# Two rings of split weights whose four slots are 16 bytes longer each

## The diff under test

Both rings of split weights get slots of UNIT + 4 words. Every access still goes to columns 0 to 2047 of a slot. `raw` is as before; it is allocated first, and the tensors behind the two rings lie 64 (w_lo) and 128 bytes (all others) further on.

```diff
         raw = sb("raw", [P, RING, UNIT])
-        w_hi = sb("w_hi", [P, RING, UNIT], F32R)
-        w_lo = sb("w_lo", [P, RING, UNIT], F32R)
+        w_hi = sb("w_hi", [P, RING, UNIT + 4], F32R)
+        w_lo = sb("w_lo", [P, RING, UNIT + 4], F32R)
```

## The program it belongs to

```python
def swiglu(h, w_gate, w_up, w_down):
    return (jax.nn.silu(h @ w_gate) * (h @ w_up)) @ w_down

def first_block(x, ...):
    for i in range(DEPTH):                                  # 2
        x = x + 0.5 * swiglu(rms_norm(x, norm_w[i, 0]), ffn_w_gate[i, 0], ffn_w_up[i, 0], ffn_w_down[i, 0])
        h = rms_norm(x, norm_w[i, 1])
        if i % N_MIXERS == 0:
            x = x + mamba2_mixer(h, ...)                    # h @ w_in: 1024 x 6176; ... @ w_out: 2048 x 1024
        else:
            x = x + mla_mixer(h, positions, ...)
        x = x + 0.5 * swiglu(rms_norm(x, norm_w[i, 2]), ffn_w_gate[i, 1], ffn_w_up[i, 1], ffn_w_down[i, 1])
    return x                                                # D_MODEL 1024, D_FF 2816
# second_block: x + short_conv(norm(x)), then x + stick_breaking(norm(x)), then a last norm
```

## Baseline

| | |
|---|---|
| time, median of 3 | 1477.36 us |
| span of the profiled execution | 1475.0 us |
| mean granted TensorE clock | 0.941 |
| TensorE matmul busy | 1363.4 us (92%), 6990 matmuls |
| weight loads busy | 1154.6 us (78%) |
| VectorE busy | 796.7 us (54%) |
| ScalarE busy | 679.2 us (46%) |
| DMA engines busy, all queues | 46% |
| ScalarE, w_hi from raw, 207 times | 385.4 us, mean 1900 ns |
| VectorE, w_lo from raw and w_hi, 207 times | 467.1 us, mean 2284 ns |
| matmuls with weights moving (xT or hT loaded) | 3 x 914 and 3 x 448 |
| matmuls with weights loaded (xT or hT moving) | 3 x 544 and 3 x 64 |

### Profiler output for the unedited kernel

The page is one execution under the profiler, slowest core; times in us unless marked ns, Lnnn a source line. Parts: engine busy times, 40 slices in busy tenths (PEclk is TensorE's granted clock), DMA queues, the critical chain, the costliest instruction groups (busy, mean ns, idle before and its releaser), DMA issues.

```text
span 1475.0 us, 18335 instructions
## 1 busy us (share of the span) xinstructions
PE 1363.4 (92%) x6990; PEld 1154.6 (78%) x6990; DVE 796.7 (54%) x933; ACT 679.2 (46%) x905; POOL 120.8 (8%) x183
## 2 busy tenths in 40 slices
PE   6999979999889999999999987688999998998877
PEld 5888859997668888888888865477888887997865
DVE  4555544787665555545545445744545534665552
ACT  5455344755454544435445355333645434334451
POOL 2000001058420000000000010200000000000000
PEclk9999988999899999999999998567999998999989
DMA  8664533542227465654565533002465563654301
GB/s 264 208 191 172 187 130 114 173 144 86 86 86 226 148 196 171 211 188 143 189 194 203 176 117 116 27 0 91 152 199 186 200 194 92 179 195 141 115 1 44
DMA packets 179662, 218.78 MB, mean 148 GB/s; under 512 B 8489, under 2 KB 132718, under 8 KB 179598
## 3 DMA queue, kind: packets, MB, share of 16 engines
q1 hardware_dynamic: 179374, 217.75, 45.4%
q0 software_dynamic: 224, 0.15, 0.1%
HBM read 216.82 MB, written 1.05 MB: 148 GB/s over the span
## 4 chain that ended last, share of the span: by engine, by line
PE 84%; DVE 8%; ACT 4%; issue 2%; DMA 0%; POOL 0%; SPq 0%; POOLq 0%; ACTq 0%; DVEq 0%
PE acc L535 25%; PE acc L537 25%; PE acc L536 25%; PE tr L552 3%; DVE w_lo L1420 2%; PE aux L867 1%; PE acc L851 1%; ACT xT_hi L1028 1%; ACT w_hi L1020 1%; DVE E L1569 1%; PE tr L750 1%; DVE conv L1611 1%; DVE xT_lo L1429 1%; ACT junk L1050 0%; DMA raw<-in_ffn_w_up 0%
## 5 line engine op out<-in xcount | busy, mean ns | idle before, releaser
L1420 DVE TENSOR_TENSOR w_lo<-raw,w_hi 128x2048 fp32r<-128x2048 f32 x207 | 467.1, 2284 | 231.5 <-ACT w_hi L1020 231.5
L1020 ACT ACTIVATE w_hi<-raw 128x2048 fp32r<-128x2048 f32 x207 | 385.4, 1900 | 164.8 <-PE acc L537 156.0
L535 PE MATMUL acc<-w_hi,xT_hi 128*128 128x512 f32 (+2 forms) x914 | 364.8, 399 | 24.6 <-DVE xT_lo L1429 12.9
L537 PE MATMUL acc<-w_hi,xT_lo 128*128 128x512 f32 (+2 forms) x914 | 358.5, 392 | 0.0
L536 PE MATMUL acc<-w_lo,xT_hi 128*128 128x512 f32 (+2 forms) x914 | 358.4, 392 | 0.0
L535 PEld LDWEIGHTS acc<-w_hi,xT_hi 128*128 128x128 f32 x914 | 177.3, 194 | 62.6 <-DVE xT_lo L1429 10.9
L537 PEld LDWEIGHTS acc<-w_hi,xT_lo 128*128 128x128 f32 x914 | 176.6, 193 | 36.1
L536 PEld LDWEIGHTS acc<-w_lo,xT_hi 128*128 128x128 f32 x914 | 177.4, 194 | 34.1
L535 PE MATMUL acc<-w_hi,hT_hi 128*128 128x512 f32 x448 | 178.5, 399 | 0.3 <-DVE y_sb L1811 0.3
L536 PE MATMUL acc<-w_lo,hT_hi 128*128 128x512 f32 x448 | 177.2, 396 | 0.0
L537 PE MATMUL acc<-w_hi,hT_lo 128*128 128x512 f32 x448 | 177.1, 395 | 0.0
(11 more groups left out here) (266 smaller groups left out, 1278.2 us busy)
## 6 DMA issues: line engine op xcount, KB each, us to landing
raw<-in_ffn_w_gate SPq DMA_DIRECT2D x88, 512.0 KB, 4.4
raw<-in_ffn_w_up SPq DMA_DIRECT2D x88, 512.0 KB, 5.5
raw<-in_ffn_w_down SPq DMA_DIRECT2D x88, 512.0 KB, 4.6
raw<-in_ssm_w_in SPq DMA_DIRECT2D x48, 512.0 KB, 4.6
raw<-in_w_in_a SPq DMA_DIRECT2D x64, 256.0 KB, 4.0
raw<-in_ssm_w_out SPq DMA_DIRECT2D x16, 512.0 KB, 4.3
raw<-in_mla_w_out SPq DMA_DIRECT2D x8, 512.0 KB, 4.0
raw<-in_w_out_a SPq DMA_DIRECT2D x8, 512.0 KB, 4.6
```

The lines of the kernel that those rows point to most:

```text
L535: pe.matmul(o, lh, rh, start=start, stop=False, skip_group_check=skip)
L537: return pe.matmul(o, ll, rh, start=False, stop=stop, skip_group_check=skip)
L1020: act.activation(w_hi[:, u % RING, 0:n], raw[:, u % RING, 0:n], ACT.Copy).then_inc(hi_ready, 1)
L1420: dve.tensor_tensor(w_lo[:, u % RING, 0:n], raw[:, u % RING, 0:n], w_hi[:, u % RING, 0:n].bitcast(F32), ALU.subtract).then_inc(lo_ready, 1)
```

## Expected

The prediction took TensorE to bound the kernel, with 84% of the chain. Its terms, nothing from ScalarE and VectorE and 0 us from TensorE's reads, summed to 0 with some clock drift: 1478 us, range 1472 to 1491 us.

## Timing with the edit

Run time went up by 0.99%.

| | before | after |
|---|---|---|
| median | 1486.76 us (4 executions, 1476.5 to 1498.02) | 1494.88 us (4 executions, 1482.35 to 1501.26) |
| ratio | | 1.0099, 95% interval 1.0053 to 1.0145 |
| profiled execution: time, span, clock | span 1475.0 us, 0.941 | 1482.35 us, span 1480.6 us, 0.942 |
| at a mean granted clock of 0.940 | 1476.8 us | 1485.3 us |

The account below looks back on a forecast made before the run.

Parts of the forecast that it names:

- TensorE bounds the kernel where the change acts: Whole kernel: TensorE is the bound, holding 84% of the chain of waits that ended last.
- No cost on ScalarE and VectorE: Writing and splitting weights: odd starts cost VectorE nothing visible; a 10% longer split would show a few us at most.
- TensorE's reads "stream as before: 0 us": Matmuls reading moving weights from shifted slots: likeliest no cost, 0 us, though no row had an odd moving start.
- The rival: Moving rows straddling 64-byte boundaries: extra reads, 6.9 ns on 3,065 matmuls, 21 us, 1498 us; no chance of its own.
- Within 2%: Whole kernel: the changed time stays within 2% of before, given 89%.

## Review

### Why the prediction missed, and what the main cause is

**The main cause.** TensorE multiplies moving weights, from the two rings w_hi and w_lo, with loaded activations: xT in most layers, hT (the hidden activations) in the down projections. At full clock, the distance between two such matmuls depends on how the starts of what moves and of what is loaded lie to one another, modulo 256 bytes. Weights of 512 columns follow one another every 227 ns where both rings agree with the activations, and every 229 to 236 ns in the kernels, slots and units shown where they don't. Longer slots broke the agreement with xT twice: by 16, 32 and 48 bytes in three slots, and by pushing w_lo 64 and the activations 128 bytes further in all four. The 2,646 matmuls with xT loaded went from 227.3 to 232.3 ns, +13.2 us; feature products gave 2.8 us back, and 8.5 us remained at the same clock. With only the activations moved by 64 bytes, slots as they were, the matmuls with xT loaded went to 233.2 ns in every slot and the kernel paid 10.1 us; with both rings and the activations moved together by 64 bytes all spacings stayed as they were.

**TensorE bounds the kernel where the change acts: right.** Its share of the chain went from 84% to 86%, and most of what the matmuls lost was seen in the time: 9.7 us summed from the spacings, 8.5 us measured.

**No cost on ScalarE and VectorE: right.** The prediction argued from the convolution's taps, at 4, 8 and 12 bytes, that an odd start costs VectorE nothing. The split took 2285 ns after 2284, the copy 1904 after 1900. The comparison itself was weaker than it was taken for: the "whole rows" of the other operation, h and sg, begin 32 bytes past a multiple of 64 themselves. The measured split decides.

**TensorE's reads "stream as before: 0 us": the step that failed.** It was taken for likeliest because no row showed a moving operand with an odd start. The term is +5.0 ns on 2,646 matmuls, 13.2 us, less 3.4 us on the others. The prediction also counted only the three shifted slots, not that w_lo and the activations lie 64 and 128 bytes further on: with that shift alone, and every slot on a multiple of 64, the kernel was 8.1 us slower. And the trace of before had the comparison, under another name: weights moved past a loaded xT every 227 ns and past a loaded hT every 233 ns, with nothing different but where hT lies, 32 bytes off. Read to two digits, a start 0.23 us after the one before, the two look the same; over twelve matmuls they are 2.72 and 2.80 us. Putting hT 32 bytes further on, where it agrees with the weights, took the down projections from 233.2 to 227.0 ns and 5.7 us off the kernel. There was a moving operand with such a start too: in 192 matmuls before, hT moves past loaded weights, every 118.3 ns, where xT moves every 119.9 ns.

**The rival had the size and not the mechanism.** The prediction's strongest way to a slower kernel was that a moving row which straddles 64-byte boundaries costs extra reads; it priced 16 columns' worth for each matmul in a shifted slot: 6.9 ns, 3,065 matmuls, 21 us, 1498 us. Per matmul the true numbers are near (2 to 7 ns where xT is loaded). But slot 0, which straddles nothing new, paid 4 ns, and with every slot on a multiple of 64 the kernel still lost 8.1 us (w_lo shifted by 64 and the activations by 128 bytes) or 10.1 us (activations alone); the matmuls with hT loaded paid nothing more, since they weren't in agreement before either; and where activations move, the disagreement saves 2 ns. So 21 us became 8.5 us.

**The range.** 1472 to 1491 us was centred on a cost of nothing and on a before of 1477 us. The median of 1494.88 us is outside, 16.9 us above the forecast of 1478 us. About 8.5 us of that are the change and 8 us the clock, 0.934 on average in the four executions; at 0.940 the changed kernel takes 1485.3 us, inside the range, so the number missed by both and neither alone would have been enough. One of the three executions of before had taken 1498.02 us. Later ones of the same kernel near that time had a clock of 0.924 to 0.926, and the range didn't make room for it. "Within 2%" was right.

The Trainium skill, page "SBUF — State Buffer", section Specifications (TRN2), gives SBUF lines of 16 bytes and a penalty for each cross to a new line. Every operand of these products begins on a multiple of 16 in all these kernels, so the count of lines alone would make none differ; the traces show a difference all the same, 227.0 ns against 233.2 ns for hT at differences of 0 and 32 bytes. The Trainium skill, page "TensorE: Matmul & The Clock Gate", section Back-to-back issue gap, puts the gap of an isolated matmul of N columns at full clock at N / 2.4 + 2.5 ns, about 216 ns for 512. No distance here is so short: 227 ns is the best level in these kernels with fp32r operands, and 223 ns the shortest single one in any of them.

**What is open.** Why 256 bytes, and which of the two reads waits, no run shows. Shifts by a whole multiple of 256 that were tried were 256 and 512 bytes, none of 1,024 or more. w_lo alone was not moved, so how much of the cost hangs on w_hi and how much on w_lo isn't separated. Nor is the difference within one matmul the whole rule. In the changed kernel the w_lo matmuls of slot 2 with hT loaded have a difference of 0, but those of w_hi around them have 192, and the next start comes 236.6 ns later. And a difference of 48 bytes gave 232.9 ns with xT loaded and 231.3 ns with hT loaded, in one kernel. Which neighbours count, none of the runs separates.

### What to carry to other kernels

Padding one buffer moves every buffer allocated after it: ask of each such edit what else has a new address, and keep pads a multiple of 256 bytes if nothing else should change (256 and 512 bytes were tried). In a kernel that is one long stream of matmuls, compare the starts of like matmuls over ten or more at nanosecond resolution, between stages too; two stages of the same shape with different spacing are a hint that costs nothing to follow. Where the granted clock wanders, compare times at the same clock, or spacings at full clock; here that showed differences of 0.3% that the raw ratios hid or reversed.

### What the runs showed of the hardware

- By difference between the starts of the 512-column moving weights and the loaded operand, modulo 256 bytes, both of the pair of rings alike: 0 bytes 227 ns; 16 bytes 231.5; 32 bytes 233.1 (xT) and 233.2 (hT before); 48 bytes 232.9 (xT) and 231.3 (hT); 64 bytes 229.4 (xT) and 229.7 (hT); 128 bytes 232.5; 192 bytes 233.3 (slots longer by 64) and 233.2 (activations moved by 64). The pairs at 32, 64 and 192 bytes come from different kernels or tensors and agree within 0.3 ns; the pair at 48 doesn't. With w_hi 128 and w_lo 192 bytes from xT the mean is 231.1 ns, less than at either alone.
- With 256 columns of activations moving and weights loaded the sign is the other way: 120.0 ns where starts agree, and, where they differ by 64 bytes, 117.5 ns in the Mamba layer and 113.3 ns in the convolution; why these two differ is open. A layout that suits one kind of product costs the other.
- The cost doesn't hang on the splits that run on ScalarE and VectorE: before, with hT loaded, the mean was 233.3 ns beside a running split (905 distances) and 233.2 ns without one (350). The single distances repeat in fours: 231, 235, 233 or 234, 234 ns.
- At the lower granted clock (0.5 in the profile's rows, 1.2 GHz) the cost is gone. In the stretches with that clock, 512-column matmuls with xT loaded start 426.7 ns apart on average, with the activations moved by 64 bytes (32 distances) as before (36 distances); that is 512 columns at 1.2 GHz with nothing on top. With the activations moved, granted clock 0.50:

```profile
1023.84 0.63 PE L538 MATMUL acc<-w_hi,xT_lo 128*128 128x512 f32 x1
1024.27 0.63 PE L536 MATMUL acc<-w_hi,xT_hi 128*128 128x512 f32 x1
1024.70 0.63 PE L537 MATMUL acc<-w_lo,xT_hi 128*128 128x512 f32 x1
1025.12 0.63 PE L538 MATMUL acc<-w_hi,xT_lo 128*128 128x512 f32 x1
```

The kernel before, granted clock 0.50:

```profile
1013.64 0.63 PE L537 MATMUL acc<-w_hi,xT_lo 128*128 128x512 f32 x1
1014.07 0.63 PE L535 MATMUL acc<-w_hi,xT_hi 128*128 128x512 f32 x1
1014.50 0.63 PE L536 MATMUL acc<-w_lo,xT_hi 128*128 128x512 f32 x1
1014.92 0.63 PE L537 MATMUL acc<-w_hi,xT_lo 128*128 128x512 f32 x1
```
